# A two-layer hybrid decoder trunk: the norms between stages in column halves, and the column sums split around the turn

**Profiler page.** One profiled execution on the slowest core, in us unless ns is written; L12 is line 12 of the kernel. 1 busy time (PEld: TensorE's weight loads), 2 busy tenths in 40 slices (PEclk: granted clock), 3 DMA queues, 4 the chain that ended last, 5 costly groups with the idle time before them and its releaser, 6 DMA issues.

```text
span 1576.0 us, 22859 instructions
## 1 busy us (share of the span) xinstructions
PE 1516.6 (96%) x7331; PEld 1258.5 (80%) x7331; DVE 1333.4 (85%) x1490; ACT 1113.0 (71%) x1394; POOL 36.1 (2%) x47
## 2 busy tenths in 40 slices
PE   5999999999999998999999999999999999999996
PEld 3888778888788876888888888888888888888885
DVE  6888778878656767989989999999999999999996
ACT  2566544444455757788788788888888888888875
POOL 1000000000000001000000000000000000000100
PEclk9999899999989999999999999999999999999998
DMA  9976689999635437999999999999999999999990
GB/s 358 392 253 216 230 308 327 328 334 322 207 108 161 148 107 221 391 396 394 393 396 381 391 379 372 393 378 368 393 380 372 392 377 373 390 362 375 397 352 29
DMA packets 214308, 506.01 MB, mean 321 GB/s; under 512 B 16962, under 2 KB 17220, under 8 KB 214244
## 3 DMA queue, kind: packets, MB, share of 16 engines
q1 hardware_dynamic: 207072, 485.55, 84.8%
q0 software_dynamic: 4224, 13.75, 2.3%
q10 hardware_dynamic: 2948, 5.90, 1.0%
HBM read 498.05 MB, written 7.09 MB: 321 GB/s over the span
## 4 chain that ended last, share of the span: by engine, by line
PE 88%; DVE 6%; ACT 3%; issue 2%; DMA 1%; SPq 0%; DVEq 0%; ACTq 0%
PE PS L1574 27%; PE PS L1576 27%; PE PS L1575 27%; PE PS L1579 4%; PE PS L1902 2%; DVE w_lo L972 2%; DMA raw<-in_ada_w 1%; DVE area L1063 1%; PE PS L1604 1%; DVE area L1023 1%; ACT area L625 1%; ACT w_hi L559 1%; DVE grow L1023 0%; PE PS L1972 0%; ACT xn L575 0%
## 5 line engine op out<-in xcount | busy, mean ns | idle before, releaser
L972 DVE TENSOR_TENSOR w_lo<-raw,w_hi 128x1024 fp32r<-128x1024 f32 x604 | 722.2, 1222 | 127.3 <-ACT w_hi L559 111.8
L559 ACT ACTIVATE w_hi<-raw 128x1024 fp32r<-128x1024 f32 x604 | 630.0, 1058 | 237.5 <-PE PS L1576 227.8
L1574 PE MATMUL PS<-w_hi,hT_hi 128*128 128x512 f32 x1280 | 504.9, 394 | 9.9 <-DVE area L1063 5.4
L1576 PE MATMUL PS<-w_hi,hT_lo 128*128 128x512 f32 x1280 | 499.2, 390 | 0.0
L1575 PE MATMUL PS<-w_lo,hT_hi 128*128 128x512 f32 x1280 | 498.9, 390 | 0.0
L1574 PEld LDWEIGHTS PS<-w_hi,hT_hi 128*128 128x128 f32 x1280 | 241.0, 188 | 62.1 <-DVE area L1063 6.2
L972 DVE TENSOR_TENSOR w_lo<-area,w_hi 128x1024 fp32r<-128x1024 f32 x224 | 266.5, 1221 | 22.3 <-ACT w_hi L559 17.4
L1576 PEld LDWEIGHTS PS<-w_hi,hT_lo 128*128 128x128 f32 x1280 | 240.7, 188 | 50.7
L1575 PEld LDWEIGHTS PS<-w_lo,hT_hi 128*128 128x128 f32 x1280 | 240.8, 188 | 49.6 <-issue 1.1
L559 ACT ACTIVATE w_hi<-area 128x1024 fp32r<-128x1024 f32 x224 | 233.2, 1060 | 32.6 <-PE PS L1576 32.4
L1574 PE MATMUL PS<-w_hi,sT_hi 128*128 128x512 f32 x560 | 223.0, 398 | 0.9 <-DVE sT_lo L1298 0.9
(11 more groups left out here) (234 smaller groups left out, 1028.9 us busy)
## 6 DMA issues: line engine op xcount, KB each, us to landing
raw<-in_moe_w SPq DMA_DIRECT2D x448, 512.0 KB, 6.2
area<-in_moe_w SPq DMA_DIRECT2D x224, 512.0 KB, 6.2
raw<-in_ada_w SPq DMA_DIRECT2D x96, 512.0 KB, 5.5
raw<-in_ffn_w SPq DMA_DIRECT2D x84, 512.0 KB, 5.1
raw<-in_w_in SPq DMA_DIRECT2D x56, 512.0 KB, 5.2
raw<-in_w_out SPq DMA_DIRECT2D x16, 512.0 KB, 3.5
ye_rows_dram<-area ACTq DMA_DIRECT2D x8, 512.0 KB, 6.6
grow<-in_ada_b POOLq DMA_DIRECT2D x4, 512.0 KB, 7.1
```

The costliest lines, as they stand in the source:

```text
L559: nc.scalar.activation(w_hi[:, w % SPLIT, :], src, ACT.Copy).then_inc(sem("hi_ready"), 1)
L972: nc.vector.tensor_tensor(w_lo[:, w % SPLIT, :], src, w_hi[:, w % SPLIT, :], ALU.subtract).then_inc(sem("raw_used"), 1)
L1574: nc.tensor.matmul(dst, a_hi, b_hi, start=start, stop=False, skip_group_check=True)
L1576: return nc.tensor.matmul(dst, a_lo, b_hi, start=False, stop=stop, skip_group_check=True)
```

**Old kernel.**

| what | value |
|---|---|
| median of 3 runs (lowest to highest) | 1581.78 us (1575.76 to 1582.11) |
| profiled execution: time, span | 1577.81 us, 1576.0 us |
| PE busy | 1516.6 us (96%) |
| DVE busy | 1333.4 us (85%) |
| ACT busy | 1113.0 us (71%) |
| chain that ended last | PE 88%, DVE 6%, ACT 3%, issue 2%, DMA 1% |
| first product of the dense stage after hand-over 0 | 189.72 us |
| first product of layer 1 after hand-over 1 | 447.20 us |
| turn of the second tile in hand-over 2 | 587.05 us |

**Reference program.**

```python
def rmsnorm(x, g):
    return x * lax.rsqrt(jnp.mean(x * x, axis=-1, keepdims=True) + EPS) * g

for i in range(2):
    h = rmsnorm(x, norm_g[i, 0]) * (1.0 + sc1) + sh1
    mixed = mixer(h @ w_in[i])                # attention heads and mLSTM heads
    y = mixed @ w_out[i]
    x = x + g1 * rmsnorm(y, norm_g[i, 1])
    h = rmsnorm(x, norm_g[i, 2]) * (1.0 + sc2) + sh2
    y = swiglu(h) if i == 0 else moe_swiglu(h)   # dense, then top 2 of 8 experts
    x = x + g2 * rmsnorm(y, norm_g[i, 3])
```

**Change tried.** The squares, the weighting, the addition and the norm go in halves of 512 columns. y times `grow` is taken before the root is known, and the multiplication by the inverse root and the addition to `xs` become one operation. The turn waits per half. The first half's sum of squares enters the root as its bias (`first_share`). The last down projection finishes the first column half of a tile before the second. Of the late column sums only those of the next norm precede the turn; the others follow it, and filler products stand between them. The third weight quarter is split after the second norm.

```diff
@@ ScalarE
+            def norm_rest(i):
+                roots[0] += 1
+                root(small[:, 2 + i:3 + i], small[:, i:i + 1], roots[0], 1.0 / D, small[:, 34 + i:35 + i])
+            def first_share(i):
+                after(nc.scalar.activation(small[:, 34 + i:35 + i], small[:, 32 + i:33 + i], ACT.Identity,
+                                           bias=eps[:, 0:1], scale=1.0 / D))
-            def between_layers(k, last, following, banks):
+            def between_layers(k, y_done, following, banks):
                 for i in range(NT):
-                    if i == 0:
-                        act.wait_ge(sem("y_first"), k + 1)
-                    else:
-                        act.wait_ge(sem("w_used"), last)
-                    junk = xn[:, i, :]
-                    norm_token(PS[:, banks[i][0]:banks[i][1] + 1, :], junk.rearrange("p (a b) -> p a b", a=2), i)
+                    for n in range(2):
+                        act.wait_ge(sem(y_done[i][n][0]), y_done[i][n][1])
+                        half, m = slice(n * NC, (n + 1) * NC), 2 * (NT * k + i) + n + 1
+                        nc.scalar.activation(xn[:, i, half], PS[:, banks[i][n], :], ACT.Square,
+                                             accum_out=small[:, 32 * (1 - n) + i:32 * (1 - n) + i + 1]
+                                             ).then_inc(sem("y_squared"), 1)
+                        act.wait_ge(sem("y_squared"), m)
+                        if n == 0:
+                            first_share(i)
+                    norm_rest(i)
                     if following is not None:
-                        plan_quarter(following, 2 * i)
-                    act.wait_ge(sem("x_added"), NT * k + i + 1)
-                    norm_token(xs[:, i, :], junk, i)
-                    if following is not None and i == 0:
-                        plan_quarter(following, 1)
+                        plan_quarter(following, i)
+                    for n in range(2):
+                        half, m = slice(n * NC, (n + 1) * NC), 2 * (NT * k + i) + n + 1
+                        act.wait_ge(sem("x_added"), m)
+                        after(nc.scalar.activation(xn[:, i, half], xs[:, i, half], ACT.Square,
+                                                   accum_out=small[:, 32 * (1 - n) + i:32 * (1 - n) + i + 1]))
+                        if n == 0:
+                            first_share(i)
+                    norm_rest(i)
+                if following is not None:
+                    plan_quarter(following, 2)
@@ VectorE
             def normalise(i):
                 invert_root(small[:, 4 + i:5 + i], small[:, 2 + i:3 + i])
-                nc.vector.tensor_scalar(xn[:, i, :], xs[:, i, :], small[:, 4 + i:5 + i], None,
-                                        ALU.mult).then_inc(sem("xn_ready"), 1)
+                for half in (slice(0, NC), slice(NC, D)):
+                    nc.vector.tensor_scalar(xn[:, i, half], xs[:, i, half], small[:, 4 + i:5 + i], None,
+                                            ALU.mult).then_inc(sem("xn_ready"), 1)
-            def post(l, sub, y, k, i):
+            def post(l, sub, banks, k, i):
-                ytmp = ytmp0 if k == 0 else ytmp1
+                ytmp, m = ytmp0 if k == 0 else ytmp1, 2 * (NT * k + i)
+                halves = (slice(0, NC), slice(NC, D))
+                for n, half in enumerate(halves):
+                    dve.wait_ge(sem("y_squared"), m + n + 1)
+                    ins = nc.vector.tensor_tensor(ytmp[:, half], PS[:, banks[n], :], grow[:, (sub, 2 * sub)[l], half], ALU.mult)
+                after(ins)
                 invert_root(small[:, 4 + i:5 + i], small[:, 2 + i:3 + i])
-                after(nc.vector.scalar_tensor_tensor(ytmp.rearrange("p (a b) -> p a b", a=2), y, small[:, 4 + i:5 + i],
-                                                     grow[:, (sub, 2 * sub)[l], :].rearrange("p (a b) -> p a b", a=2),
-                                                     ALU.mult, ALU.mult))
-                nc.vector.tensor_tensor(xs[:, i, :], xs[:, i, :], ytmp, ALU.add).then_inc(
-                    sem("x_final" if k == 3 else "x_added"), 1)
+                for half in halves:
+                    nc.vector.scalar_tensor_tensor(xs[:, i, half], ytmp[:, half], small[:, 4 + i:5 + i], xs[:, i, half],
+                                                   ALU.mult, ALU.add).then_inc(sem("x_added"), 1)
...
             between_layers(0, 1, 1, ("in", 1, 0), DENSE_BANKS)
             dve.wait_ge(sem("late_cols_summed"), 1)
             mod_columns(1, 0, 4, 0)
-            mod_columns(1, 6, 4, 0)
-            mod_scale(1, 0)
+            mod_scale(1, 0).then_inc(sem("late_cols_taken"), 1)
+            plan_quarter(("in", 1, 0), 2)
+            split_turned()
+            dve.wait_ge(sem("late_cols_summed"), 2)
+            mod_columns(1, 6, 4, 7)
             mod_scale(1, 1).then_inc(sem("late_cols_taken"), 1)
-            split_turned()
@@ TensorE, turn
-                    pe.wait_ge(sem(src_sem), counts[i])
                     for b in range(4):
+                        if b % 2 == 0:
+                            pe.wait_ge(sem(src_sem), 2 * counts[i] - 1 + b // 2)
@@ TensorE, mixer
                 def meanwhile():
                     if l:
-                        return keep_busy(4)
+                        return keep_busy(3)
                     for n in range(6, 10):
+                        if n % 2 == 0:
+                            keep_busy(1)
                         ins = ada_reduce(n)
                     ins.then_inc(sem("ada_summed"), 1)
                 turn("xn_ready", (4 * l + 3, 4 * l + 4), SIDES, meanwhile)
                 if l == 0:
                     pe.wait_ge(sem("ada_taken"), 7)
-                keep_busy(2)
+                    keep_busy(1)
+                else:
+                    keep_busy(2)
@@ TensorE, end of the dense stage
+            def last_down():
+                ch = NCH - 1
+                for q in range(PASS_Q - 4, PASS_Q):
+                    pe.wait_ge(sem("raw_used"), dense.raw(q))
+                pe.wait_ge(sem("sT_lo_done"), dense.chunk(ch))
+                for b in range(NT):
+                    c = dense.turned_cols(ch, b)
+                    for n in range(2):
+                        for qq in range(4):
+                            w = dense.split_static(PASS_Q - 4 + qq) % SPLIT
+                            ins = three(PS[:, 4 + 2 * b + n, :], sT_hi[:, qq, c], sT_lo[:, qq, c],
+                                        w_hi[:, w, n * NC:(n + 1) * NC], w_lo[:, w, n * NC:(n + 1) * NC], False, qq == 3)
+                            if b == NT - 1 and n == 1:
+                                ins.then_inc(sem("w_used"), 1)
+                        if b == 0 or n == 0:
+                            ins.then_inc(sem("y_first"), 1)
-            for i in range(NT):
-                for q in range(PASS_Q - 4, PASS_Q):
-                    hidden_quarter(dense, q, i)
+            last_down()
+            def late_columns(pieces, bank):
+                for n in pieces:
+                    if n % 2 == 0:
+                        keep_busy(1, 1)
+                    ins = columns(acc1[:, LATE_PLACE[1, n], :], PS[:, bank, 4 * n:4 * n + 4])
+                ins.then_inc(sem("late_cols_summed"), 1)
             pe.wait_ge(sem("raw_used"), RAW_AT[("ada", *LATE_ADA[-1]), 7] + 1)
-            for n in (0, 1, 2, 3, 6, 7, 8, 9):
-                ins = columns(acc1[:, LATE_PLACE[1, n], :], PS[:, 0, 4 * n:4 * n + 4])
-            ins.then_inc(sem("late_cols_summed"), 1)
+            late_columns((0, 1, 2, 3), 0)
             turn("xn_ready", (5, 6), NEXT_TURNED)
+            late_columns((6, 7, 8, 9), 7)
```

More of the change, by code:

```diff
@@ L106 @@
 LATE_PLACE = {p: n for n, p in enumerate([(1, 4), (1, 5), (1, 10), (1, 11), (0, 10), (0, 11)] +
-                                         [(1, n) for n in (0, 1, 2, 3, 6, 7, 8, 9)])}
+                                         [(1, n) for n in (2, 3, 8, 9, 0, 1, 6, 7)])}
 LATE_AFTER = [4 + n * (PASS_Q - 9) // (8 * len(LATE_ADA)) for n in range(8 * len(LATE_ADA))]
@@ L374, in expert @@
                 return self._v(n, 1)
-            def blocks_of(self, tile):
-                return range(self.blocks) if tile is None else [tile]
             def turned_cols(self, ch, b):
@@ L504, in _ @@
             stabilisers(0)
-            pool.wait_ge(sem("x_added"), 2)
+            pool.wait_ge(sem("x_added"), 2 * NT)
             pool.wait_ge(sem("ada_taken"), 7)
@@ L515, in _ @@
             for i in range(NT):
-                pool.wait_ge(sem("xn_ready"), 7 + i)
+                pool.wait_ge(sem("xn_ready"), 2 * (7 + i))
                 pool.dma_start(xn_rows[i * P:(i + 1) * P, :], xn[:, i, :]).then_inc(sem("rows_stored"), 16)
@@ L565, in plan_quarter, with root @@
                 hi_quarter(raw[:, r % RAW, :], w, w - SPLIT + 1 if w >= SPLIT else None)
-            def root(dst, src, n, scale):
```

(56 more changed lines are left out.)

**Effect.** The edit hardly moved the run time (+0.2%).

The changed kernel takes 1581.91 us (median of 20 executions, 1579.39 to 1589.08). Twenty executions of the kernel before beside it have a median of 1579.1; the three shown above stood high with 1581.78. The ratio is 1.002, 95% interval 1.0011 to 1.0029: about 3 us slower, where I had forecast 4.7 us less. The profiled execution took 1581.46 us, its span is 1579.7 us.

The account below looks back on a forecast made before the run. TensorE was taken to bound the kernel (PE 88% of the chain of waits). Minus 2.0 us before the experts, 2.0 after the dense stage and 0.7 after the first mixer made minus 4.7 of 1581.78: 1577 us, range 1569 to 1582.

Parts of the forecast that it names:

- The wait for all four splits, plus 1.0 us: Hand-over after the dense stage: last down projection waits until the last split ends at 421.8, not starting at 420.79; plus 1.0.
- The second tile is turned as soon as the first column sums end, and the column order costs nothing: Hand-over after the dense stage: y complete 432.8, first columns to 437.9, both turns to 440.1 us; no column-order cost entered.
- From the last product of y to layer 1 12.4 us, with the clock held by fillers: Hand-over after the dense stage: y complete 432.8, layer 1 starts at 445.2 instead of 447.20 us, minus 2.0.
- a clock that falls in spite of the fillers: Late columns cost 6 us plus 1.7 per filler; layer 1 about 4 us late, kernel about 1584; no separate chance given.
- Fillers among the sums are worth their time: Late column sums after the dense stage: fillers should hold the clock, each half taking 3.2 plus 1.9 of fillers, 5.1 us.
- The norms ahead of the experts save 2.0 us: Hand-over before the experts: norms in halves bring the turn at 585.0 instead of 587.05 us, minus 2.0.
- Minus 0.7 us after the first mixer: Hand-over after the first mixer: VectorE late, 32 reductions between turns, fillers added and one removed behind; minus 0.7 us.

**Why the prediction was wrong.**

The main cause of the measured 0.2% is the new form of the last down projection of the dense stage: it waits for all four weight splits, and it goes by column halves. With that alone put back, and everything else of the change kept, the kernel took 1571.5 us in two sets of runs, 0.9935 and 0.9953 of the kernel before, where the changed one has 1.002. Without it the change would have been a gain of about 8 us; with it the gain is lost and 3 us more. The 3 us over the kernel before also went when this form was kept and all late column sums were put back ahead of the turn, without fillers: 0.9993 (0.998 to 1.0007). So it takes this form and the split late sums together to make the kernel slower. Only the down projection by quarters together with the late sums and their fillers made it faster: without the fillers it was 0.9988, with the sums and all fillers as before 0.9992.

- *The wait for all four splits, plus 1.0 us.* Right, and only a little small: the gap ahead of the projection grew from 3.85 to 5.10 us.
- *The second tile is turned as soon as the first column sums end, and the column order costs nothing.* This step failed. The column order holds the four weight slots until the last column half, so ScalarE stood 2.38 us ahead of the next stage's first split, with the first tile's x ready behind it. The second tile's first half of xn came 7.25 us after y's last product; with quarter order it comes after 5.65. I had both tiles turned from 5.1 us after y on, and had not looked at which slots the early splits wait for. With the column order kept and the waits one by one, TensorE stood idle for 1.29 us ahead of the second turn at full clock; in the changed kernel it was 0.21, as half clock had already slowed the first turn.
- *From the last product of y to layer 1 12.4 us, with the clock held by fillers.* This step failed too, and by more. The size was right for a kernel that I did not have: with the down projection by quarters it is 12.42 us at a granted clock of 1.00. In the changed kernel it was 16.48 at 0.76, with half clock in 436.4 to 443.3 and 446.7 to 453.5 us. The same filler took 1.02 us at 431.42 and 1.92 at 440.75. Of the 4.06 us between the two, 0.21 is idle time of TensorE and the rest is the same work done slower. The clock fell at 436.4 us, before the second tile's norm was late, so the late norm is not what made it fall. I had named a clock that falls in spite of the fillers as the way to the other side, with 1584 us, but the sum held nothing for it.
- *Wait and order together.* With the waits one by one, order kept, the ratio was 0.9992; with the order by quarters, wait kept, 1.0004; with both put back 0.9935 and 0.9953. The stretch from y to layer 1 goes 16.48, 14.55, 14.09, 12.42. Of the 10 us that both bring (1581.9 to 1571.5), 1.3 are the wait and 4.1 this stretch. The rest is open. The mean granted clock is 0.990 and 0.991 against 0.984 in the changed kernel, this stretch included, but outside these two terms one profiled execution took 0.9 us more than that of the changed kernel and the other 8.7 less. Why the clock holds better when both are put back was not shown.
- *Fillers among the sums are worth their time.* Right, with the down projection by quarters: without them the clock in this stretch fell from 1.00 to 0.60 and the kernel took 1576.9 instead of 1571.5 us. In the changed kernel itself the same fillers did not hold it.
- *The norms ahead of the experts save 2.0 us.* The mechanism was right, the size 1.46 us: 7.44 became 5.98 in every kernel with halves. In the changed kernel's trace the weighting still ended 0.44 us after the root, and from the start of the square of x to the turn it took 0.38 us more than before. What I left out is what follows: the routing went from 22.82 us at full clock to 26.49 at 0.81 in the profiled executions, which is more than the norms saved. With the halves alone, all fillers as before, it took 24.45, and the whole kernel was at 0.9992, no gain that can be told from none. A fourth filler between the turns, put back alone, gave 1.0008 (0.9992 to 1.0025), from which neither a loss by its absence nor none can be told. That the halves make the clock fall there was not shown: only one trace of the kernel before is on record.
- *Minus 0.7 us after the first mixer.* It was plus 0.4 in the profile (13.72 to 14.14), but one kernel (the last down projection put back) showed 11.65 and 16.27 us there in two executions, at granted clocks of 1.00 and 0.61; a term of this size can't be read from one trace.

**What to carry to other kernels.**

When a consumer's order is changed so that its first results come sooner, look at what it then holds longer: a ring slot that is freed later stops the next user, and an engine that takes its work in order stops everything behind that. Before small work is moved onto TensorE's path, price it at both clock levels: 16 column sums took 1.84 us at full clock here, and 32 took 6.82 at half. And test the parts of a bundle alone: here the whole was 0.2% slower, and the whole without one loop order and its wait 0.5% faster.

**What the runs showed that I had not expected.**

TensorE's granted clock fell at different places in executions of one and the same kernel. In two executions of the kernel with the down projection by quarters, half clock took 27.3 and 6.8 us ahead of 1540 us, and the spans were 1575.1 and 1565.6. The stretch after the first mixer shows it (windows of the two; the first is the slower one):

```profile
175.20:191.30 16.10, 14.08 (x56) 10.92 (x55) 9.41 (x17) 9.61 (x23) 2.20 (x5) 0.61 0.33 104
```

```profile
173.90:185.30 11.40, 8.23 (x55) 6.29 (x54) 9.38 (x17) 9.52 (x23) 1.97 (x4) 1.00 0.48 150
```

The Trainium skill, in TensorE: Matmul & The Clock Gate, Part 1, says of the ramp at a kernel's start that the same kernel measures different numbers of half-speed products, by the phase of the clock gate. These two executions agree in kind, and show it in the middle of a kernel. VectorE is busy for the same 9.4 us in both; TensorE needs 14.08 or 8.23 us for 56 and 55 listed products. So single traces of two kernels may differ by more here than a change of this kind is worth, and the terms that took one of two values in every trace, by the kernel's form (3.76 to 3.85 or 5.10, 5.65 or 7.25, 5.98 or 7.44 us), are those to build on.
